# Own-token weight units moved behind a step's second half, and VectorE's next low part moved ahead of the head's decays

## The chip, the cores and the metric

The kernel runs as one program on the eight cores of one Trainium2 chip. Each core computes the output of 32 of the 256 latent tokens and needs no data of another core while it runs. The metric is the device time of the slowest core in microseconds; lower is better.

## The reference, cut to what matters

One layer of a bidirectional backbone over 256 latent tokens and 256 context tokens, width 2048. A modulated RMSNorm is followed by one wide input projection whose columns feed two token mixers. Mixer A (16 heads, key width 128) is a gated linear recurrence in raster order, mixer B (4 heads, key width 256) a gated linear attention in column-major order; both run forward and backward:

```python
f_f = lb[:A_KW] + (1.0 - lb[:A_KW]) * jax.nn.sigmoid(a_ff)      # decay of a channel and token
S_t = diag(f_t) S_{t-1} + k_t v_t^T ;  o_t = S_t^T q_t           # k_t = 1 - f_t in mixer A
y = sigmoid(m_a) * (o_a @ w_pa) + sigmoid(m_b) * (o_b @ w_pb)    # o_a, o_b normed and gated
x = x + gate * (y @ w_out) ;  return rms_norm(x, final_norm_g)
```

All inputs are fp32. A core needs the keys and decays of all 512 tokens for every head, and the other projections only for its own 32 tokens.

## The kernel before, in words

The stream of weights is 256 tiles of 128 x 2048 fp32 (1 MiB each), sent by SyncE in one fixed order through a ring of five slots (`RING`; a few further slots join late). SyncE issues the transfer of a tile when the tile that held its slot has been used up; `places()` fixes which that is.

There are two kinds of tile. A **K tile** holds the weights of one key projection over all 512 tokens. It is used in two halves. For each half ScalarE makes a rounded copy `w_hi` (`split_hi`, line 979), VectorE the remainder `w_lo` (`split_lo`, line 1237), and TensorE multiplies both with the hidden states in three products of eight tiles each: 24 matmuls, lines 843, 845 and 846 (`key_half`). `w_hi` and `w_lo` have one buffer for each half, so the high part of a half can be made once TensorE has done the same half of the step before. An **M tile** is one unit of an own-token projection: four matmuls of 32 tokens each, 128 x 512, which the profile counts as eight (`group_unit`, line 671).

The middle of the kernel is a loop of 40 steps (`K_STEPS`). Steps 0 to 7 do the second halves of mixer B's eight K tiles. Steps 8 to 39 are mixer A's: step k takes one K tile (both halves) and three units, four in steps 6 to 11, and gives the decays of one head in one direction. Even steps from 8 on have matmuls of 384 columns, odd ones of 512. After its halves and units a step has side work (`side_steps`): the 'score' matmuls of a head (line 817) in every even step, their transposition ('scT', line 782) in every odd one, eight 'lev' products of mixer B (line 792) in steps 11 to 18, the 'unperm' product (line 801) in step 20, transpositions and weighted sums 'g' (lines 706, 715) in steps 21 to 26, and 'alev' products of mixer A (line 827) from step 33 on.

TensorE, ScalarE and VectorE each have the loop written out in their own order. In iteration k, VectorE makes the low parts of both halves of step k, takes in the side work of step k - 1 (for 'lev' a long chain, `level_b`), and then runs `head_a` (lines 1491 to 1522) on the keys of step k - 1: scans that give the decayed keys of one head and direction. The 'score' matmuls at the end of an even step k wait for the `head_a` of that same VectorE iteration. ScalarE in iteration k makes both high parts of step k, takes the keys of step k - 1 out of PSUM (line 1073) and then copies side results.

In step k TensorE does the first half, `len(STEP_UNITS[k]) // 2` units (one of three, two of four), the second half, the rest of the units, and the side work. In the slot order of steps 12 to 27, the K tile of step k + 1 takes the slot of the third unit of step k - 1, the second and third unit's tiles of step k those of the first and second unit of step k - 1, and the first unit's tile of step k + 1 that of step k's own K tile. In steps 28 to 33 the K tile of step k + 1 takes the slot of the second unit of step k - 1, and for the K tiles of steps 35 to 39 it is that of the first unit of the step two before.

Of the kernel before, what the change touches and what calls it, by code (L numbers as in the profile page):

```python
# [78 lines left out]
K_STEPS = B_TILES + 2 * A_HEADS  # L79

LONG_STEPS = range(6, 12)
STEP_UNITS, _u = [], M_HEAD
# [12 lines left out]
LEV_STEP = OUT_STEP + B_TILES  # L95
# [191 lines left out]
def build_program():  # L287
# [27 lines left out]
    with ExitStack() as stack:  # L315
# [164 lines left out]
        def arrived(eng, what):  # L480
            slot, before, _ = PLACES[AT[what]]
            eng.wait_ge(raw_here[slot], 16 * (before + 1))
            return raw[slot]
# [13 lines left out]
        def after_read(eng, key):  # L497
            bank, before = USE[key]
            eng.wait_ge(bank_read[bank], before + 1)
# [121 lines left out]
        def _(pe):  # L621
            def group_unit(u):

                name, kt = M_UNITS[u]
                bank = ps_m[M_BANK[name]]
                if kt == 0:
                    if M_BEFORE[name]:
                        pe.wait_ge(m_read[M_BANK[name]], M_BEFORE[name])
                    if name in ("mod0", "mod1", "gate"):
                        pe.wait_ge(c_act_done, 1)  # L630
                    elif name == "bv":
                        for k in (KT - 2, KT - 1):
                            after_read(pe, ("gM", k))
                    elif name in ("pb", "pa", "out"):
                        after_read(pe, ({"pb": "obT", "pa": "oaT", "out": "yT"}[name],))
                    elif name == "bq":
                        pe.wait_ge(own_done, 1)
                    elif name != "ai":
                        pe.wait_ge(own_done, 2)
                elif name == "bq" and kt == KT // 4:  # L640
                    pe.wait_ge(own_done, 2)
                w = arrived(pe, ("M", u))
                if name == "ai":
                    after_read(pe, ("gaM", kt))
                    for i in range(4):
                        for j in range(4):
                            head = 4 * j + i
                            mm = pe.matmul(bank[j * OWN:(j + 1) * OWN, i * P:(i + 1) * P],  # L648
                                           g_a[kt % SUMS][:, head * OWN:(head + 1) * OWN], w[:, head * P:(head + 1) * P],
                                           start=kt == 0 and i == 0, stop=kt == KT - 1, skip_group_check=True)  # L650
                elif name == "bq":
                    for part in range(2):
                        k = 2 * kt + part
                        at = part * (UNIT // 2)
                        for j in range(4):
                            mm = pe.matmul(bank[j * OWN:(j + 1) * OWN, 0:B_DK], h_own[:, k, :],  # L656
                                           w[:, at + j * B_DK:at + (j + 1) * B_DK], start=k == 0, stop=k == KT - 1)
                else:
                    for j in range(4):
                        if name in ("mod0", "mod1"):  # L660
                            lhs = c32[:, kt, :]
                        elif name == "gate":
                            lhs = strided(cc_act, kt, [[0, OWN]])
                        elif name == "bv":
                            lhs = g_b[:, kt, j * OWN:(j + 1) * OWN]
                        elif name in ("pb", "pa", "out"):
                            at = (kt % 4) * P + (kt // 4) * OWN
                            lhs = o_t[:, at:at + OWN]
                        else:
                            lhs = h_own[:, kt, :]  # L670
                        mm = pe.matmul(bank[j * OWN:(j + 1) * OWN, :], lhs, w[:, j * CH:(j + 1) * CH],  # L671
                                       start=kt == 0, stop=kt == KT - 1)
                mm.then_inc(m_used, 1)
# [178 lines left out]
            for u in range(HALVES_AT[-1] + 1):  # L852
                if u in HALVES_AT:
                    n = HALVES_AT.index(u)
# [46 lines left out]
            for k in range(K_STEPS):  # L901
                bank = ps_k[k % 2]
                first_slot = MID if k >= B_TILES and (k - B_TILES) % 2 == 0 else 0
                dst = bank[:, 0:SLOTS - first_slot]

                if k == 1:
                    pe.wait_ge(rank_read, 1)
                elif 2 <= k < B_TILES + 2:
                    pe.wait_ge(bk_read, k - 1)
                elif k >= B_TILES + 2:  # L910
                    pe.wait_ge(k_read, k - B_TILES - 1)
                if k < B_TILES:
                    key_half(B_TILES + k, dst, 1)
                    for n, u in enumerate(STEP_UNITS[k]):
                        if n == 2:
                            decays_of(k)
                        group_unit(u)
                else:
                    for half in range(2):
                        key_half(2 * k + half, dst, half, first_slot)  # L920
                        if half == 0:
                            decays_of(k)
                        middle = len(STEP_UNITS[k]) // 2
                        for u in (STEP_UNITS[k][middle:] if half else STEP_UNITS[k][:middle]):
                            group_unit(u)
                for step in side_steps(k):
                    if step[0] != "z":
                        side(step)
# [303 lines left out]
        def _(dve):  # L1232
            def split_lo(n):
                k, half = divmod(n, 2)
                slot = PLACES[AT[("K", k)]][0]
                dve.wait_ge(hi_done, n + 1)
                dve.tensor_tensor(w_lo[half][:, :], raw[slot][:, half * (UNIT // 2):(half + 1) * (UNIT // 2)],  # L1237
                                  w_hi[half][:, :].bitcast(F32), ALU.subtract).then_inc(lo_done, 1)
# [10 lines left out]
            n = 2 * A_HEADS  # L1249
# [22 lines left out]
            for part in range(2):  # L1272
# [18 lines left out]
                for kt in range(k0, k0 + KT // 2):  # L1291
# [6 lines left out]
                    n = PARTS_EARLY + (kt - k0) // 2  # L1298
# [175 lines left out]
            def sum_in(kind, kt):  # L1474
                dve.drain()
                key = (kind + "M", kt)
                bank = bank_filled(dve, key)
                dve.tensor_copy(g_b[:, kt, :], bank[:, 0:P]).then_inc(read_of(key), 1)
# [173 lines left out]
            for k in range(K_STEPS + 1):  # L1652
                before = side_steps(k - 1) if k else []
                for n in splits(k):
                    split_lo(n)
                if 0 < k <= B_TILES:
                    keys_in(k - 1)
                for step in before:
                    kind, i = step[0], (step[1] if len(step) > 1 else None)
                    if kind == "rankP":  # L1660
                        rank_in()
                    elif kind == "pm":
                        keys_b(i)
                    elif kind == "outT":
                        scores_turned(i)
                    elif kind == "ownT":
                        own_turned()
                    elif kind == "out":
                        scores_out(i)
                    elif kind == "lev":  # L1670
                        level_b_in(i)
                        if i + 1 <= B_LEVELS:
                            level_b(i + 1)
                    elif kind == "unperm":
                        unpermuted()
                    elif kind == "alev":
                        level_a_in(*step[1:])
                        if step[2] < A_LEVELS:
                            level_a(0, step[2] + 1)
                    elif kind == "g" and i:  # L1680
                        sum_in("g", i - 1)
                if k > B_TILES:
                    head_a(k - 1 - B_TILES)
                for step in before:
                    if step[0] == "z":
                        outside_b(step[1], 0)
                        outside_b(step[1], 1)
                for step in side_steps(k) if k < K_STEPS else []:
                    if step[0] == "g" and step[1] < KT:
                        hidden_sum(step[1])  # L1690
                if k == LEV_STEP:
                    level_b(0)
                if k == EARLY_STEP:
                    level_a(0, 0)
                if k - 1 in ends:
                    group_out(ends[k - 1])
# [173 lines left out]
```

## Time and profile before

| what | value |
|---|---|
| three runs shown | 919.9 us median (905.36 to 920.51) |
| profiled execution | 902.85 us |
| span of its slowest core (core 3) | 900.4 us |
| spans of the eight cores | 892.7 to 900.4 us |
| TensorE busy in the span | 802.7 us (89%) |
| VectorE, ScalarE, GpSimd busy | 408.0, 258.5, 57.3 us |
| HBM traffic | 277.54 MB, mean 308 GB/s |

The span runs from the first to the last instruction of a core; the profiled execution's own time is 2.45 us longer. Times in rows are microseconds from the start of the span. A row of the timeline is one instruction, or several alike merged with their count; what stands in brackets is the idle time of its engine ahead of it and who ended that.

### The profile page before, as it was taken

How to read it: one execution, taken by the hardware profiler on the slowest of the kernel's cores; microseconds unless marked ns; L12 is line 12 of the kernel's file. 1: busy time of each engine (PE TensorE's matmuls, PEld its weight loads, DVE VectorE, ACT ScalarE, POOL GpSimd, SP SyncE). 2: the span in 40 equal slices, each digit the busy share in tenths (PEclk: the TensorE clock that was granted, in tenths of full speed). 3: DMA queues.
4: the chain of work that ended last, by engine and by line, in shares of the span. 5: the costliest groups of instructions: out<-in, count | busy, mean ns of one | idle time of the engine just before them, and what ended most of it. 6: DMA issues, size and time to landing. Idle time of an engine off the chain costs nothing.

```text
span 900.4 us, 15232 instructions; the slowest of 8 cores (892.7 to 900.4 us)
## 1 busy us (share of the span) xinstructions
PE 802.7 (89%) x5493; PEld 526.2 (58%) x5493; DVE 408.0 (45%) x929; ACT 258.5 (29%) x415; POOL 57.3 (6%) x64
## 2 busy tenths in 40 slices
PE   1476899998989989999999999999999996999755
PEld 0032556555637657677777777676777773677210
DVE  1205115226646677888564455344456556332001
ACT  2226116217746722212123222212322211111100
POOL 1000010202211200000000000000000012400000
PEclk9997999999989989999999999999999998999885
DMA  8999999999799998988987675799999799899995
GB/s 266 345 344 342 319 339 334 297 321 330 241 338 323 312 318 297 319 297 294 339 295 306 213 301 191 279 347 305 316 337 320 302 331 321 289 341 349 338 325 208
DMA packets 39208, 277.54 MB, mean 308 GB/s; under 512 B 4752, under 2 KB 5088, under 8 KB 5856
## 3 DMA queue, kind: packets, MB, share of 16 engines
q1 hardware_dynamic: 37152, 268.71, 86.6%
q10 hardware_dynamic: 720, 4.21, 1.4%
q0 software_dynamic: 1264, 3.66, 1.3%
q8 instruction: 45, 0.74, 0.3%
q14 instruction: 27, 0.22, 0.1%
HBM read 276.30 MB, written 0.26 MB: 307 GB/s over the span
## 4 chain that ended last, share of the span: by engine, by line
PE 70%; DMA 20%; DVE 3%; ACT 3%; issue 2%; DVEq 2%; ACTq 1%; SPq 0%; POOL 0%; POOLq 0%
DMA raw<-weights 16%; PE bank L843 14%; PE bank L671 14%; PE bank L845 13%; PE bank L846 13%; DMA raw_late<-weights 4%; PE bank L706 2%; PE bank L648 2%; PE bank L696 2%; PE bank L691 2%; PE bank L715 2%; PE bank L692 1%; PE bank L817 1%; PE bank L656 1%; PE bank L753 1%
## 5 line engine op out<-in xcount | busy, mean ns | idle before, releaser
L843 PE MATMUL bank<-h_hi,w_hi 128*128 128x512 f32 (+1 forms) x640 | 246.7, 385 | 1.7 <-DVE w_lo L1237 1.7
L845 PE MATMUL bank<-h_lo,w_hi 128*128 128x512 f32 (+1 forms) x640 | 238.0, 372 | 0.0
L846 PE MATMUL bank<-h_hi,w_lo 128*128 128x512 f32 (+1 forms) x640 | 237.8, 372 | 0.0
L1237 DVE TENSOR_TENSOR w_lo<-raw,w_hi 128x1024 fp32r<-128x1024 f32 x76 | 92.5, 1224 | 199.1 <-ACT w_hi L979 198.7
L979 ACT ACTIVATE w_hi<-raw 128x1024 fp32r<-128x1024 f32 x76 | 80.2, 1058 | 304.2 <-DMA raw<-weights 169.1
L843 PEld LDWEIGHTS bank<-h_hi,w_hi 128*128 128x128 f32 x640 | 122.2, 191 | 54.1 <-issue 39.9
L846 PEld LDWEIGHTS bank<-h_hi,w_lo 128*128 128x128 f32 x640 | 121.6, 190 | 16.3
L845 PEld LDWEIGHTS bank<-h_lo,w_hi 128*128 128x128 f32 x640 | 121.9, 190 | 14.1
L671 PE MATMUL bank<-raw,small 128*32 128x512 f32 x256 | 44.9, 786 | 49.2 <-DMA raw<-weights 38.0
L671 PE MATMUL bank<-raw,h_own 128*32 128x512 f32 x616 | 78.5, 612 | 4.5 <-DMA raw<-weights 4.5
L671 PEld LDWEIGHTS bank<-raw,small 128*32 128x32 f32 x256 | 6.5, 121 | 75.4 <-issue 75.4
L671 PEld LDWEIGHTS bank<-raw,h_own 128*32 128x32 f32 x616 | 15.0, 109 | 39.5 <-issue 39.5
L671 PE MATMUL bank<-raw,e_state 128*32 128x512 f32 x168 | 26.6, 729 | 5.8 <-DMA raw<-weights 4.0
L595 POOL TENSOR_TENSOR a_state<-a_state,b_state 128x512 f32<-128x512 f32 x16 | 20.2, 1283 | 132.6 <-ACT b_state L1108 132.6
L614 POOL TENSOR_TENSOR h_sum_a<-h_hi,h_lo 128x512 f32<-128x512 f32 x16 | 20.4, 1307 | 99.5 <-PE bank L846 82.4
L1205 ACT ACTIVATE w_hi<-bank 128x512 fp32r<-128x512 f32 x16 | 9.6, 598 | 57.1 <-PE bank L706 57.1
L617 POOL DMA_DIRECT2D e_state<-rows x4 | 2.2, 541 | 331.8 <-DVEq L1620 197.5
L1073 ACT ACTIVATE a_state<-bank 128x384 f32<-128x384 f32 (+1 forms) x32 | 17.4, 544 | 17.3 <-PE bank L846 12.1
L1703 DVE TENSOR_TENSOR w_lo<-bank,w_hi 128x512 fp32r<-128x512 f32 x16 | 11.1, 692 | 22.4 <-ACT w_hi L1205 22.1
L1521 DVE TENSOR_TENSOR a_state<-a_state 128x352 f32<-128x352 f32 (+1 forms) x32 | 18.9, 592 | 2.8 <-issue 0.4
L671 PE MATMUL bank<-raw_late,e_state 128*32 128x512 f32 x104 | 15.0, 659 | 3.9 <-DMA raw_late<-weights 3.9
L1517 DVE TENSOR_TENSOR_SCAN a_state<-a_state,cols 128x479 f32<-128x479 f32 x16 | 18.1, 1130 | 0.0
(265 smaller groups left out, 916.1 us busy)
## 6 DMA issues: line engine op xcount, KB each, us to landing
raw<-weights SPq DMA_DIRECT2D x211, 1024.0 KB, 9.6
b_state<-weights SPq DMA_DIRECT2D x21, 1024.0 KB, 10.4
raw_late<-weights SPq DMA_DIRECT2D x18, 1024.0 KB, 12.6
a_state<-weights SPq DMA_DIRECT2D x6, 1024.0 KB, 12.0
xs<-tokens ACTq DMA_DIRECT2D x4, 1024.0 KB, 23.7
e_state<-rows POOLq DMA_DIRECT2D x5, 256.0 KB, 8.7
e_state<-level_masks_b POOLq DMA_DIRECT2D x1, 448.0 KB, 9.1
perm_s<-perm POOLq DMA_DIRECT2D x1, 384.0 KB, 11.3
```

The costliest lines, as they stand in the source:

```text
L595: pool.tensor_tensor(fB[n % 2], fB[n % 2], zab[n % 2], ALU.add).then_inc(lf_ready, 1)
L614: pool.tensor_tensor(h_sum_a[:, kt, :], h_hi[:, kt, :].bitcast(F32), h_lo[:, kt, :].bitcast(F32), ALU.add).then_inc(tail_sum, 1)
L648: mm = pe.matmul(bank[j * OWN:(j + 1) * OWN, i * P:(i + 1) * P], g_a[kt % SUMS][:, head * OWN:(head + 1) * OWN], w[:, head * P:(head + 1) ...
L671: mm = pe.matmul(bank[j * OWN:(j + 1) * OWN, :], lhs, w[:, j * CH:(j + 1) * CH], start=kt == 0, stop=kt == KT - 1)
L691: pe.matmul(bank[:, :], hi, sc_hi[t], start=t == 0, stop=False)
L843: pe.matmul(dst, hi, h_hi[:, kt, first_slot:SLOTS], start=n < 2 * B_TILES and i == 0 or kt == 0, stop=False)
L845: pe.matmul(dst, hi, h_lo[:, kt, first_slot:SLOTS], start=False, stop=False)
L846: mm = pe.matmul(dst, lo, h_hi[:, kt, first_slot:SLOTS], start=False, stop=n < 2 * B_TILES and i == KT // 2 - 1 or kt == KT - 1)
L979: act.activation(w_hi[half][:, :], w[:, half * (UNIT // 2):(half + 1) * (UNIT // 2)], ACT.Copy).then_inc(hi_done, 1)
L1237: dve.tensor_tensor(w_lo[half][:, :], raw[slot][:, half * (UNIT // 2):(half + 1) * (UNIT // 2)], w_hi[half][:, :].bitcast(F32), ALU.subtra ...
L1517: dve.tensor_tensor_scan(e[:, 1:o0], f[:, 0:o0 - 1], ones(o0 - 1), 1.0, ALU.mult, ALU.mult)
L1521: dve.tensor_tensor(e[:, 0:o0], e[:, 0:o0], k[:, 0:o0], ALU.mult).then_inc(kk_read, 1)
```

## The change

In steps 8 to 39 TensorE no longer runs units between the two halves: both halves come one after the other (with mixer B's decay products, 'z', still between them in steps 8 and 9), and then all three or four units in one bunch. In VectorE's iteration k, from 11 to 38, the low part of the first half of step k + 1 is made ahead of `head_a` instead of at the start of iteration k + 1. Every wait inside `split_lo`, `split_hi`, `key_half` and `head_a` is as before, and so is the order of the weight stream and of the slots.

```diff
@@ TensorE, steps 8 to 39
                         key_half(2 * k + half, dst, half, first_slot)
                         if half == 0:
                             decays_of(k)
-                        middle = len(STEP_UNITS[k]) // 2
-                        for u in (STEP_UNITS[k][middle:] if half else STEP_UNITS[k][:middle]):
-                            group_unit(u)
+                    for u in STEP_UNITS[k]:
+                        group_unit(u)
@@ VectorE, iteration k
                 for n in splits(k):
-                    split_lo(n)
+                    if n % 2 or k <= LEV_STEP:
+                        split_lo(n)
@@ VectorE, the same iteration, after the side work of step k - 1
+                if LEV_STEP <= k < K_STEPS - 1:
+
+                    split_lo(2 * k + 2)
                 if k > B_TILES:
                     head_a(k - 1 - B_TILES)
```

`LEV_STEP` is 11, `K_STEPS` 40 and `B_TILES` 8.

## Rows read from the trace of the kernel before

**Rows 1.** The page's first line.
```profile
span 900.4 us, 15232 instructions; the slowest of 8 cores (892.7 to 900.4 us)
```

**Rows 2.** Stretches: length, busy time (count) of PE, PEld, DVE, ACT, POOL; clock; DMA.
```profile
342.65:452.08 109.43, 108.42 (x751) 78.57 (x751) 86.11 (x166) 23.55 (x32) 0.54 (x1) 1.00 0.88 310
...
584.48:664.21 79.73, 79.73 (x503) 57.35 (x503) 37.28 (x85) 20.86 (x31) 0.54 (x1) 1.00 0.92 322
```

**Rows 3.** TensorE's waits over the span: total, times, longest.
```profile
PE bank L772 <- DVE b_state L1387: 5.0, 2, 2.5
...
PE bank L817 <- DVE a_state L1522: 4.4, 1, 4.4
...
PE bank L843 <- DVE w_lo L1237: 1.7, 2, 1.0
```

**Rows 4.** Timeline of TensorE in step 28: start, duration, instruction.
```profile
588.38 0.33 PE L845 MATMUL bank<-h_lo,w_hi 128*128 128x384 f32 x1
588.56 0.34 PE L846 MATMUL bank<-h_hi,w_lo 128*128 128x384 f32 x1
...
589.82 0.45 PE L843 MATMUL bank<-h_hi,w_hi 128*128 128x384 f32 x1
590.10 0.34 PE L845 MATMUL bank<-h_lo,w_hi 128*128 128x384 f32 x1
...
594.21 1.92 PE L671 MATMUL bank<-raw,b_state 128*32 128x512 f32 x16
595.95 0.62 PE L817 MATMUL bank<-a_state 128*32 128x128 f32 x14
```

**Rows 5.** Timeline of ScalarE, VectorE and TensorE in and just before step 16.
```profile
395.82 1.06 ACT L979 ACTIVATE w_hi<-raw 128x1024 fp32r<-128x1024 f32 x1 [2.94 <-PE bank L846]
396.98 1.23 DVE L1237 TENSOR_TENSOR w_lo<-raw,w_hi 128x1024 fp32r<-128x1024 f32 x1 [1.09 <-ACT w_hi L979]
398.03 0.42 PE L843 MATMUL bank<-h_hi,w_hi 128*128 128x384 f32 x1
405.08 0.32 DVE L1491 SCALAR_TENSOR_TENSOR a_state<-a_state,cols,mask_a 128x96 f32<-128x96 f32 x1 [0.19 <-issue]
405.96 1.06 ACT L979 ACTIVATE w_hi<-raw 128x1024 fp32r<-128x1024 f32 x1 [7.31 <-DMA raw<-weights]
408.56 0.18 DVE L1522 TENSOR_TENSOR a_state<-small,a_state 128x32 f32<-128x32 f32 x1
409.96 0.62 PE L817 MATMUL bank<-a_state 128*32 128x128 f32 x14
```

**Rows 6.** SyncE's issues from 396 to 399 us, by source line.
```profile
L554 SPq DMA_DIRECT2D raw<-weights x3: 328/328/390, 396.8 to 398.3; - x3
...
DMA to landing us min/median/max: 6.3/8.1/10.3
```

**Rows 7.** Timeline of ScalarE and TensorE in steps 20, 22, 28 and 34.
```profile
462.44 2.00 ACT L979 ACTIVATE w_hi<-raw 128x1024 fp32r<-128x1024 f32 x2 [9.13 <-DMA raw<-weights]
465.22 0.64 PE L817 MATMUL bank<-a_state 128*32 128x128 f32 x14
...
488.83 1.06 ACT L979 ACTIVATE w_hi<-raw 128x1024 fp32r<-128x1024 f32 x1 [3.89 <-PE bank L846]
495.91 0.66 PE L706 MATMUL bank<-ident_s,b_state 128*128 128x128 f32 x4
...
590.16 1.06 ACT L979 ACTIVATE w_hi<-raw 128x1024 fp32r<-128x1024 f32 x1 [5.06 <-DMA raw<-weights]
...
669.40 1.06 ACT L979 ACTIVATE w_hi<-raw 128x1024 fp32r<-128x1024 f32 x1 [4.07 <-DMA raw<-weights]
677.16 0.64 PE L817 MATMUL bank<-a_state 128*32 128x128 f32 x14
```

**Rows 8.** Stretches with the granted clock, columns as in the second group.
```profile
323.10:330.00 6.90, 6.22 (x15) 4.96 (x16) 5.83 (x16) 0.28 (x1) 0.00 (x0) 0.51 0.98 361
383.00:390.00 7.00, 6.63 (x33) 4.60 (x33) 6.46 (x10) 0.00 (x0) 0.00 (x0) 1.00 0.93 315
```

## The prediction

> **What bounds the kernel now.** I read the page's head, then stretches of the loop, then TensorE's waits, then the timeline of single steps. The sum below is made against the profiled execution, 902.85 us, whose slowest core spans 900.4 [rows 1]; the median of the runs shown, 919.9, stands 1.9% above it, the lowest, 905.36, 0.3%. In the stretches from step 12 to 19 and from step 28 to 33 TensorE is busy all but 1.0 us of 189 at full clock, while VectorE is busy 86.1 of 109.4 us in the first and 37.3 of 79.7 in the second, and the DMA engines about 0.9 [rows 2]. So the loop is TensorE's own work laid end to end: it waits 1.7 us for a low part in all, 5.0 for mixer B's chain, and 4.4 behind the last step [rows 3]. Little is to be won beyond the length of that work; any new wait shows in full.
>
> **The units in one bunch.** In step 28 the matmuls of the first half start 0.18 apart, so after 588.56 the next would start at 588.74; the lone unit pushes it to 589.82 (1.08), and the first two matmuls of the second half are 0.28 apart, 0.10 more: 1.18. The two units of the bunch take 594.21 to 595.95, 0.87 each [rows 4]. A unit moved into the bunch saves 1.18 - 0.87 = 0.31 us; over the 28 steps 12 to 39 that is **-8.7**.
>
> **Steps 8 to 11.** TensorE waits 2.5 in step 10 for a mixer-B chain [rows 3] that starts with ScalarE's high part after step 9's second half. Two units (1.74 [rows 4]) no longer stand ahead of that half's end, so I take **-1.7**; bounds 0 and -6 (the whole wait, and 3.4 for the half clock that follows it, below).
>
> **The end.** Step 39's last unit now fills 0.87 of the 4.4 us behind the loop [rows 3]: **-0.9**.
>
> **The moved low part.** This decides. The low part needs ScalarE's high part, which needs step k's first half done and the K tile of step k + 1 landed. `head_a`, which before ran as soon as VectorE was free, now queues behind that wait, and the 'score' matmuls of every even step wait for it. Two DMA effects come with the bunch: three slots come free together, at the step's end, and the K tile of steps 13 to 28 stands third in that queue.
>
> Step 16 starts at 398.03. Its next K tile lets ScalarE start at 405.96, 7.93 in. From there: high part 1.06, 0.10 to VectorE (395.82 + 1.06 to 396.98), low part 1.23, 0.17 of gap, `head_a` 3.66 (405.08 to 408.56 + 0.18): done at 412.18, 14.15 in. TensorE stood at the score at 409.96, 11.93 in, and is there 0.31 sooner: it waits 14.15 - 11.62 = 2.5 us [rows 5]. That is the lower end, with the tile landing as now. Upper end: the bunch's first issue comes one unit (0.87) ahead of 396.83, at 395.96; the third tile of a bunch of three landed 10.3 after an issue at 398.3, 11.8 after the first issue at 396.8 [rows 6]. So the tile lands at 407.8, not at about 405.9: 1.9 later, a wait of 4.4. The slot order puts the tile third, so I take 4.4 for each of the four even steps 12 to 18: **+17.6** (10 to 17.6). The one wait of 1.0 us for a low part in this stretch goes: **-1.0** (step 11's 0.7 is in the line above).
>
> By the Trainium skill (DMA: Bandwidth & Descriptors, Anatomy of one DMA) a transfer costs about 2.0 us plus its bytes over 436 GB/s; an estimate from that is 4.4 us for a tile alone and 9.2 for the third of a bunch, where the row has 11.8. By it the tile would land no later than now, the waits would be 2.5 us, and the sum 7.6 us lower.
>
> Step 20 starts at 452.08 [rows 2]; its K tile comes even later, 462.44, so `head_a` ends at 462.44 + 6.22 = 468.66, against a score at 465.22 - 0.31 [rows 7]: **+3.8**.
>
> Steps 22, 24 and 26 are long, so the tile is there in time: the high part starts at 488.83 on the half's end, `head_a` would end at 495.05, the hidden sum after it (one 128 x 512 addition, half of the 1.23 that 128 x 1024 takes [rows 5]) at 495.7, and TensorE wants it at 495.91 - 0.31 = 495.6 [rows 7]: 0.1 each, **+0.3** (to 3.3, were the tile 1 us late).
>
> Steps 28, 30 and 32: start 584.48 [rows 2], high part at 590.16 [rows 7], `head_a` done at 596.38, score wanted at 595.95 - 0.31 [rows 4]: 0.7 as the lower end. Here the tile stands second of the bunch; in rows 6 the second landed 8.1 after its own issue, which came between 396.8 and 398.3, so about 9 after the first. From an issue 2.07 us ahead of the step, as for step 16 (398.03 - 395.96), that is 582.4 + 9 = 591.4, `head_a` done at 597.6, a wait of 2.0; 1.9 us later than now, as in step 16, would make it 2.6. I take 2.0: **+6.0** (2.1 to 7.8). From step 34 on the tile stands first, lands 5.2 into the step (669.40), and the level products stand ahead of the score, so nothing is added (step 34's start 664.21 [rows 2]; `head_a` would end at 675.6 and the score before was at 677.16 [rows 7]).
>
> **The clock.** After TensorE's 2.5 us idle in step 10 the next 6.9 us were granted 0.51, the 1.2 GHz level; after the 1.0 us idle ahead of 383.4 the clock stayed at 1.00 [rows 3, 8]. Half of 6.9 us is 3.4 us lost in a step that is TensorE's own. I charge it to the five waits of about 4 us: **+17.0** (0 to 27, the three of 2.0 us included).
>
> Sum: -8.7 - 1.7 - 0.9 + 17.6 - 1.0 + 3.8 + 0.3 + 6.0 + 17.0 = +32.4, so 902.85 + 32.4 = **935**.
>
> **The rivals.** A: the waits come, but the clock stays full, as after the 1.0 us wait: 32.4 - 17.0 = +15.4, 918.3. For it: inside the loop one idle is all there is to go by. Against: 2.5 us was enough there, and the waits forecast are longer. Chance 0.17. B: the tile lands no later than now (the queue drains faster than in rows 6) and the clock stays full: 10 + 3.8 + 0.3 + 2.1 - 12.3 = +3.9, 906.8; chance 0.14. The estimate from the Trainium skill (DMA: Bandwidth & Descriptors, Anatomy of one DMA) leads to B's landing. C ends on the other side: the K tile lands early enough that the moved low part is over before `head_a` is due. Place: ScalarE's wait at 405.96. For a score at 11.62 in, the high part must start by 11.62 - 6.22 = 5.4, so the tile must land 2.5 us sooner than in row 405.96; steps 22 to 26 and 34 show such landings, the four steps 12 to 18 don't, and the change gives the tile no earlier slot. Then only the savings are left: -8.7 - 1.0 - 1.7 - 0.9 = -12.3, 890.6. Chance 0.07.
>
> **How the numbers follow.** The forecast, waits followed by the half level, has 0.62; with short waits it is 902.85 + 3.9 + 17 = 924, with all upper ends 902.85 + 49 = 952. The range starts at B, 906, and ends at 955, which is 952 and the 0.3% between the profile and the lowest run; C and a little above are left out. This kernel's measurement tells about 2%, 18 us, from no change. Slower by that: nearly all of the forecast and half of A, which lies near the line: 0.69. Within: the rest of A, B, most of C: 0.29. Faster: 0.02, since all savings together reach it only with steps 8 to 11 at their bound.
>
> **What would show it.** Right: TensorE waiting at L817 for VectorE's L1522 in steps 12 to 20, 2.5 to 4.4 us each, VectorE idle ahead of L1237 with L1491 behind it, ScalarE's wait for the K tile of steps 13 to 19 ending 8 to 10 us into the step, and the clock at 0.5 for some 7 us after each wait. The bunch is right if L671 stands as one row of 24 for about 2.6 us and no unit between halves. Wrong: no wait at L817, or K tiles landing 5 us in, which is C; waits with clock 1.00 throughout are A; a tail behind step 39 that is not about 0.9 us shorter, counted from the last second half, breaks that line.

## The result, and the profile after

The changed kernel takes 960.33 us in the median of 4 runs (952.93 to 964.99), the kernel before 914.77 beside it: a ratio of 1.058, 95% interval 1.055 to 1.061, so 5.8% slower. Some executions of either kernel fall in a slower state of the chip, as two of the four of the kernel before did (919.9 and 920.51), and the ratio leaves such runs out. The direction was forecast, the size was not: 935 was predicted, and 960 lies above the range's upper end of 955. The profiled execution took 961.48 us. Its slowest core is core 6, the other seven span 938.6 to 947.7; the trace of before is that of core 3. Steps are therefore compared one by one, and no verdict rests on the difference of the two spans. Rows and steps of the changed kernel are those of core 6 unless another core is named; it is also the slowest in two of the other three runs (950.3 and 956.5).

The page of the changed kernel: its first line, TensorE's busy time, and the chain that ended last by engine.

```profile
span 958.8 us, 15232 instructions; the slowest of 8 cores (938.6 to 958.8 us)
...
PE 815.8 (85%) x5493; PEld 551.0 (57%) x5493; DVE 410.0 (43%) x929; ACT 257.7 (27%) x415; POOL 57.6 (6%) x64
...
PE 50%; DMA 32%; DVE 8%; ACT 3%; issue 3%; DVEq 3%; ACTq 1%; SPq 1%; POOL 0%; POOLq 0%
```

TensorE's busy time rose by 13 us with the same count of instructions; the clock further down goes with that. The rest of the loss is idle time. TensorE's waits (total, times, longest), against [rows 3]:

```profile
PE bank L817 <- DVE a_state L1521: 34.9, 9, 6.6
...
PE bank L706 <- DVE b_state L1586: 10.1, 3, 4.2
PE bank L792 <- DVE b_state L1427: 6.1, 1, 6.1
```

(Numbers of lines in this part of the program are one lower than before: L1521 is the L1522 of [rows 3], L978 is L979, L1236 is L1237.) The score's wait was 4.4 us, all of it behind the loop; now it is 34.9, of which 30.4 lie in the loop. The other two lines are new: hidden sums, and step 11's first level product.

Stretches of the changed kernel, columns as in [rows 2]: steps 12 to 19; steps 28 to 33; the 6.5 us before step 15's bunch gives up its slots; 7 us around the end of step 16's wait.

```profile
349.37:481.39 132.02, 115.22 (x751) 86.45 (x751) 88.97 (x168) 23.80 (x33) 0.54 (x1) 0.91 0.68 242
...
636.47:724.61 88.14, 81.22 (x502) 60.02 (x503) 35.09 (x83) 21.29 (x30) 0.00 (x0) 0.96 0.86 300
...
404.00:410.50 6.50, 6.50 (x37) 4.43 (x39) 4.38 (x13) 2.03 (x2) 0.00 (x0) 1.00 0.01 4
...
428.10:435.10 7.00, 5.45 (x25) 4.19 (x26) 6.45 (x11) 0.28 (x1) 0.00 (x0) 0.51 0.99 380
```

Steps 12 to 19 last 132.0 us where they lasted 109.4, and TensorE is idle for 16.8 of them instead of 1.0 [rows 2]. The third line shows that this is no lack of bandwidth: for 6.5 us the DMA engines are busy 0.01, because no slot is free. SyncE's waits from 396 to 414 show it: for 13.1 us it waits for the matmuls of a unit (L671) to use up a slot.

```profile
SPq L541 <- PE bank L671: 14.1, 3, 13.1
```

Then four tiles are asked for at once. The last line of the stretches is the granted clock behind a wait: 0.51, the 1.2 GHz level, as in [rows 8].

Step 16 in the timeline of ScalarE, VectorE and TensorE (the step starts with the row at 412.42), to set beside [rows 5], and with it SyncE's issues from 410 to 413, as in [rows 6]:

```profile
412.42 0.42 PE L843 MATMUL bank<-h_hi,w_hi 128*128 128x384 f32 x1
...
420.94 2.78 PE L671 MATMUL bank<-raw,h_own 128*32 128x512 f32 x24
...
423.18 2.00 ACT L978 ACTIVATE w_hi<-raw 128x1024 fp32r<-128x1024 f32 x2 [10.15 <-DMA raw<-weights]
424.34 1.23 DVE L1236 TENSOR_TENSOR w_lo<-raw,w_hi 128x1024 fp32r<-128x1024 f32 x1 [5.28 <-ACT w_hi L978]
425.73 0.32 DVE L1490 SCALAR_TENSOR_TENSOR a_state<-a_state,cols,mask_a 128x96 f32<-128x96 f32 x1 [0.16 <-issue]
...
429.21 0.19 DVE L1521 TENSOR_TENSOR a_state<-small,a_state 128x32 f32<-128x32 f32 x1
...
429.65 1.08 PE L817 MATMUL bank<-a_state 128*32 128x128 f32 x14 [5.49 <-DVE a_state L1521]
```

```profile
L554 SPq DMA_DIRECT2D raw<-weights x4: 328/447/750, 410.4 to 412.9; - x4
...
DMA to landing us min/median/max: 5.9/9.3/13.3
```

This is the chain that the prediction drew, link by link: ScalarE waits for the K tile, the low part waits for ScalarE, `head_a` stands behind it, the score waits for `head_a`. ScalarE starts 10.8 us into the step (7.9 before) and 12.8 us after the bunch's first issue (11.8 forecast). The bunch is one row of 24.

Step 24, in the same view, and the issues of the bunch ahead of it:

```profile
568.60 2.09 ACT L978 ACTIVATE w_hi<-raw 128x1024 fp32r<-128x1024 f32 x2 [7.04 <-DMA raw<-weights]
...
569.76 1.22 DVE L1236 TENSOR_TENSOR w_lo<-raw,w_hi 128x1024 fp32r<-128x1024 f32 x1 [8.29 <-ACT w_hi L978]
...
574.63 0.18 DVE L1521 TENSOR_TENSOR a_state<-small,a_state 128x32 f32<-128x32 f32 x1
574.73 1.89 DVE L1586 TENSOR_TENSOR b_state<-h_hi,h_lo 128x512 f32<-128x512 f32 x3
...
575.66 1.08 PE L706 MATMUL bank<-ident_s,b_state 128*128 128x128 f32 x4 [3.42 <-DVE b_state L1586]
```

```profile
L554 SPq DMA_DIRECT2D raw<-weights x4: 327/410/1199, 554.9 to 557.9; - x4
...
DMA to landing us min/median/max: 6.5/10.6/13.0
```

The step starts at 560.94. The tile that the prediction took to be there in time comes 7.7 us into it, 13.7 us after the bunch's first issue, and the hidden sums take over the wait.

How late it comes differs from core to core. Core 0 of the same execution, whose step 24 starts at 545.50: ScalarE's row, and the wait for the hidden sums in all three steps.

```profile
550.75 1.06 ACT L978 ACTIVATE w_hi<-raw 128x1024 fp32r<-128x1024 f32 x1 [4.63 <-DMA raw<-weights]
...
PE bank L706 <- DVE b_state L1586: 5.6, 3, 2.6
```

There the tile comes 5.2 us into the step, and the step lasts 17.38 us instead of core 6's 22.32. On cores 0 to 5 the tile of step 24 comes 5.2 to 5.6 us in; only core 7 is as late as core 6 (8.0).

Step 11, in the same view:

```profile
340.17 2.00 ACT L978 ACTIVATE w_hi<-raw 128x1024 fp32r<-128x1024 f32 x2 [12.87 <-DMA raw<-weights]
...
341.33 1.23 DVE L1236 TENSOR_TENSOR w_lo<-raw,w_hi 128x1024 fp32r<-128x1024 f32 x1 [14.54 <-ACT w_hi L978]
...
346.43 0.18 DVE L1521 TENSOR_TENSOR a_state<-small,a_state 128x32 f32<-128x32 f32 x1
346.75 1.23 DVE L1427 TENSOR_TENSOR b_state<-b_state 128x1024 f32<-128x1024 f32 x1
...
348.23 1.08 PE L792 MATMUL bank<-b_state,small 128*32 128x128 f32 x16 [6.12 <-DVE b_state L1427]
```

VectorE is idle for 14.54 us ahead of the first moved low part. Only after it come `head_a` and the first operation of mixer B's level chain, for which step 11's first level product waits.

### The profile page after: what moved, and what is told of

The parts are those of the page before. It is cut to its first block, busy times and chain, and to the rows that moved or that the text cites. A ratio compares the mean times of both kernels' runs of the same rounds, so it can differ in the third digit from the quotient of the medians.

```text
span 958.8 us, 15232 instructions; the slowest of 8 cores (938.6 to 958.8 us)
## 1 busy us (share of the span) xinstructions
PE 815.8 (85%) x5493; PEld 551.0 (57%) x5493; DVE 410.0 (43%) x929; ACT 257.7 (27%) x415; POOL 57.6 (6%) x64
## 4 chain that ended last, share of the span: by engine, by line
PE 50%; DMA 32%; DVE 8%; ACT 3%; issue 3%; DVEq 3%; ACTq 1%; SPq 1%; POOL 0%; POOLq 0%
DMA raw<-weights 29%; PE bank L671 9%; PE bank L843 9%; PE bank L845 8%; PE bank L846 8%; DMA raw_late<-weights 3%; DVE w_lo L1236 2%; PE bank L648 2%; PE bank L696 2%; PE bank L706 1%; PE bank L691 1%; ACT w_hi L978 1%; DVE a_state L1516 1%; PE bank L692 1%; PE bank L817 1%
## 5 line engine op out<-in xcount | busy, mean ns | idle before, releaser
L843 PE MATMUL bank<-h_hi,w_hi 128*128 128x512 f32 (+1 forms) x640 | 248.7, 389 | 0.0
L845 PE MATMUL bank<-h_lo,w_hi 128*128 128x512 f32 (+1 forms) x640 | 242.2, 378 | 0.0
L846 PE MATMUL bank<-h_hi,w_lo 128*128 128x512 f32 (+1 forms) x640 | 241.3, 377 | 0.0
L1236 DVE TENSOR_TENSOR w_lo<-raw,w_hi 128x1024 fp32r<-128x1024 f32 x76 | 92.7, 1223 | 257.9 <-ACT w_hi L978 256.8
L978 ACT ACTIVATE w_hi<-raw 128x1024 fp32r<-128x1024 f32 x76 | 79.3, 1056 | 305.0 <-DMA raw<-weights 159.7
L843 PEld LDWEIGHTS bank<-h_hi,w_hi 128*128 128x128 f32 x640 | 125.6, 196 | 29.1 <-issue 13.6
L846 PEld LDWEIGHTS bank<-h_hi,w_lo 128*128 128x128 f32 x640 | 124.6, 195 | 17.2
L845 PEld LDWEIGHTS bank<-h_lo,w_hi 128*128 128x128 f32 x640 | 125.3, 196 | 15.3
L671 PE MATMUL bank<-raw,small 128*32 128x512 f32 x256 | 44.2, 778 | 51.2 <-DMA raw<-weights 39.9
L671 PE MATMUL bank<-raw,h_own 128*32 128x512 f32 x616 | 74.4, 603 | 4.3 <-DMA raw<-weights 4.3
L671 PEld LDWEIGHTS bank<-raw,small 128*32 128x32 f32 x256 | 6.6, 121 | 76.2 <-issue 76.2
L817 PE MATMUL bank<-a_state 128*32 128x128 f32 x224 | 14.1, 351 | 34.9 <-DVE a_state L1521 34.9
L671 PEld LDWEIGHTS bank<-raw,h_own 128*32 128x32 f32 x616 | 16.6, 109 | 42.6 <-issue 42.6
L817 PEld LDWEIGHTS bank<-a_state 128*32 128x32 f32 x224 | 8.5, 133 | 39.6 <-issue 39.3
L671 PE MATMUL bank<-raw,e_state 128*32 128x512 f32 x168 | 24.3, 682 | 4.4 <-DMA raw<-weights 2.4
L706 PE MATMUL bank<-ident_s,b_state 128*128 128x128 f32 x64 | 12.4, 327 | 10.9 <-DVE b_state L1586 10.1
L715 PE MATMUL bank<-small,b_state 128*128 128x128 f32 x128 | 21.4, 324 | 0.0
```

The costliest lines, as they stand in the source:

```text
L706: mm = pe.transpose(bank[:, t * P:(t + 1) * P], h_sum[:, t * P:(t + 1) * P], ident[:, :])
L715: mm = pe.matmul(bank[:, 0:P], hT[kt % 2][:, t * P:(t + 1) * P], sc_b[:, t, :], start=t == 0, stop=t == TILES - 1)
L817: mm = pe.matmul(bank[t * OWN:(t + 1) * OWN, 0:P], q_dir[:, d, :], ext[d][:, at], start=d == 0 or t == 0, stop=d == 1)
L843: pe.matmul(dst, hi, h_hi[:, kt, first_slot:SLOTS], start=n < 2 * B_TILES and i == 0 or kt == 0, stop=False)
L845: pe.matmul(dst, hi, h_lo[:, kt, first_slot:SLOTS], start=False, stop=False)
L846: mm = pe.matmul(dst, lo, h_hi[:, kt, first_slot:SLOTS], start=False, stop=n < 2 * B_TILES and i == KT // 2 - 1 or kt == KT - 1)
```

## The experiments

Theory: the moved low part puts `head_a`, and in steps 11 and 22 to 26 the work behind it, after a K tile that lands late, and the bunch makes it land later; each wait is followed by a stretch at the lower clock. Rival 1: the bunch alone does the harm, because all slots come free late. Rival 2: VectorE's new order does it whenever the tile lands. All ratios are against the kernel before, on the same chip.

**The bunch alone.** The first hunk of the diff, nothing else.

> Only the units are bunched; VectorE's order is that of before. Theory (the moved low part holds head_a back behind the landing of the K tile; the bunch only adds to that by making the tile third in the queue): no wait at the score (L817), the K tile of steps 13 to 19 lands about 9.7 us into the step, its low part is ready near 12.2, just when TensorE wants it, so 0 to 0.5 us of wait in even steps against 0.31 saved in every step: ratio to before 0.985 to 1.000. Rival 1 (the bunch is the cost: the late tile starves TensorE itself, whatever VectorE's order): TensorE waits 2 to 4 us for the low part (L843) in each even step of 12 to 32, half clock behind it, ratio 1.02 to 1.04.

Measured: 908.35 us, ratio 1.0029 (1.0006 to 1.0051). Step 16 of it (start: a transposition's end at 406.1), timeline of TensorE and ScalarE:

```profile
406.06 0.33 PE L782 MATMUL bank<-ident_s,sc_turn 128*128 128x128 f32 x1
...
416.35 2.00 ACT L978 ACTIVATE w_hi<-raw 128x1024 fp32r<-128x1024 f32 x2 [9.58 <-DMA raw<-weights]
...
417.71 0.62 PE L817 MATMUL bank<-a_state 128*32 128x128 f32 x14
```

and its waits:

```profile
PE bank L843 <- DVE w_lo L1236: 8.4, 5, 3.3
...
PE bank L817 <- DVE a_state L1521: 4.6, 1, 4.6
```

The K tile comes 10.2 us into the step, nearly as late as in the changed kernel (10.8), and the score waits for nothing: the only score wait is the one behind the loop. So rival 1's lateness is real, and alone it costs little. But the gain I expected is missing too. Steps 21 to 38 are 0.35 to 0.40 us shorter each (12.80 to 12.43 in steps 36 and 38; 0.74 in step 24), steps 10, 12, 13 and 20 are 2.3, 4.8, 1.0 and 2.4 longer: there the late tile now holds up TensorE itself, at L843 for the low part or at a unit.

**The low part alone.** The two VectorE hunks, nothing else.

> Only the low part is moved; units stand in both halves as before. Theory: the K tile lands as before (about 7.9 us into steps 12 to 18), head_a ends 14.2 in against a score at 11.9: waits of 2.2 us in four steps, near 3.5 in step 20 and near 0.5 in steps 28 to 32, the 6 us at step 11's first level product, and 2 to 3 us of half clock behind each wait over 2 us: 20 to 35 us in all, ratio 1.02 to 1.04. Rival 1 (the bunch is the cost): ratio 0.995 to 1.005. Rival 2 (VectorE is simply short of time, the tile has no part in it): ratio about that of both parts together, 1.05 to 1.06.

Measured: 939.0, ratio 1.034 (1.026 to 1.043). Its waits:

```profile
PE bank L817 <- DVE a_state L1522: 21.9, 7, 4.9
...
PE bank L792 <- DVE b_state L1428: 3.6, 1, 3.6
```

Steps 22, 24 and 26 last 17.02, 17.04 and 14.89 us (16.68, 17.04 and 14.89 before): without the bunch the tile is in time there, as the prediction said. Steps 14 to 20 pay, on this run's slowest core more than expected: the score waits 4.1, 5.0, 2.3 and 4.5 us there (2.2 expected, 3.5 in step 20), and step 12's not at all. The tile came 9.5 and 10.6 us into steps 14 and 16 (7.7 and 7.9 before), though nothing was bunched; on core 0 of the same run it came 8.4 and 6.3 us in. So a late tile is not the bunch's doing alone. +0.3% and +3.4% make +3.7%; some two of the 5.8 points, one to three by this run's interval, arise only where both are done. By steps, the changed kernel is 14.4 us longer than this one in steps 22, 24 and 26 and 2.9 in step 11; its other seven cores are 2.4 to 6.4 us longer in those three steps.

**Both, with the K tile sent first.** From step 12 on a step's K tile stands two places earlier in the stream (three for that of step 12), right behind the first unit of the step before, so that it takes the slot that comes free first:

```diff
-    elif _k > B_TILES:
+    elif B_TILES < _k <= 11:
         STREAM.append(("K", _k))
 ...
         STREAM.append(("M", _u))
+        if _u == STEP_UNITS[_k][0] and 11 <= _k < K_STEPS - 1:
+            STREAM.append(("K", _k + 1))
```

> Both parts of the change, and from step 12 on the K tile of step k + 1 is sent two places earlier in the stream, so that it is the first of the bunch instead of the third. Theory: it lands 4 to 5 us into the step, the moved low part waits only for the first half, waits at the score shrink to under 1 us (VectorE's level chain is then the bound in steps 12 to 18), the 6 us of step 11 stay: ratio 0.99 to 1.01. Rival 2 (VectorE short of time, head_a late whatever the tile does): waits of 3 us and more stay at L817, ratio over 1.03.

Measured: 907.96, ratio 1.0032 (1.0015 to 1.0049). Its waits (two lines longer, so L819 is the score, L673 a unit, L980 the high part), and ScalarE's row in step 16, which starts at 403.31:

```profile
PE bank L673 <- DMA raw<-weights: 53.8, 31, 4.7
...
PE bank L819 <- DVE a_state L1523: 5.3, 3, 4.6
...
407.84 1.06 ACT L980 ACTIVATE w_hi<-raw 128x1024 fp32r<-128x1024 f32 x1 [3.91 <-PE bank L848]
```

VectorE's order is that of the changed kernel. ScalarE starts 4.5 us into the step, on the end of the half and no longer on the tile, and the score waits 0.7 us in the loop instead of 30.4. Steps 14, 16 and 18 last 12.91, 12.85 and 12.11 us (17.44, 18.24, 18.85 in the changed kernel). Rival 2 falls, and the theory's first half stands: it is the K tile's landing that decides. The bunch's gain is lost here in steps 10, 12 and 20, which are 2.2, 4.3 and 3.7 us longer than before, mostly at units whose tiles come late.

**The kernel before, with the K tile sent first.** The same edit of the stream, neither part of the change.

> The kernel before with nothing but the K tile sent two places earlier from step 12 on. Theory: TensorE waits for no K tile in the kernel before but once (1.0 us in step 14), so the ratio is 0.997 to 1.002, and what the sixth kernel gains comes from the bunch. Rival (the late K tiles already cost time before): ratio under 0.995.

Measured: 906.24, ratio 0.9991 (0.9960 to 1.0022). The order of the stream alone does nothing, so in the run with both parts it is not a gain of its own that hid the waits.

**The bunch, VectorE's order of before, K tile first.** The first hunk and the edit of the stream.

> Bunched units, VectorE's order of before, the K tile sent first of the bunch. Theory: the savings of the bunch alone, 0.31 in each of 28 steps and the shorter chain of steps 9 and 10, nothing waits: ratio 0.98 to 0.99, faster than before. Rival 1 (the bunch starves TensorE): units or low parts waited for, ratio 1.00 or more.

Measured: 906.67, ratio 1.0014 (0.9995 to 1.0033). Missed: no score wait in the loop, 0.36 less in nearly every step, but steps 10, 12 and 20 are 2.3, 4.8 and 6.4 us longer, in steps 12 and 20 at units whose own tiles now come late. The bunch's gain is lost to the same ring of five slots by another door.

**Both, the move one iteration later.** It starts with step 13's low part, so that step 11 has the old order:

```diff
-                    if n % 2 or k <= LEV_STEP:
+                    if n % 2 or k <= LEV_STEP + 1:
 ...
-                if LEV_STEP <= k < K_STEPS - 1:
+                if LEV_STEP < k < K_STEPS - 1:
```

> Both parts, but the low part is moved from VectorE's iteration 12 on instead of 11. Theory (step 11 lost 5 us because the moved low part held back the head's decays and, behind them, the first level product): the 6.1 us wait at L792 and the half clock behind it go, ratio to before 0.005 to 0.008 lower than that of the whole change (1.058), the rest unchanged. Rival (step 11 is long because of the bunch of four units and late tiles): the step keeps its length and the ratio stays within 0.003 of 1.058.

Measured: 960.78, ratio 1.057 (1.052 to 1.063), no gain. The score's waits in it:

```profile
PE bank L817 <- DVE a_state L1521: 44.7, 9, 9.4
```

Step 11 is 17.50 us instead of 24.02, and step 12's score waits 9.4 us instead of 0.5. The wait only moved: the tiles are as late, and the first moved low part pays, wherever it stands. So step 11 is no place of its own; it took the wait that the prediction had charged to step 12.

**Both, TensorE kept at work.** Ahead of the score in steps 14, 16, 18 and 20, 18 to 26 products go into a bank that nobody reads, so that most of the wait is work. This adds work and takes none away:

```diff
+                    if step[0] == "score" and k in FILL:
+                        pe.wait_ge(bank_read["g"], B_TILES)
+                        for _ in range(FILL[k]):
+                            pe.matmul(ps["g"][:, :], h_hi[:, 0, 0:P], h_hi[:, 0, :], start=True, stop=True)
```

> Both parts, and TensorE does 18, 21, 24 and 26 needless products of 128 x 512 into an unused bank (0.23 us each, 4 to 6 us) in steps 14, 16, 18 and 20 just ahead of the score, where it only waits otherwise. Theory (each long wait is followed by the half clock): the clock stays at full behind these four, steps 15, 17, 19 and 21 go from 16.8, 16.4, 15.5 and 20.1 us to about 14.3, 14.3, 14.0 and 18.2, and the whole is 8 to 10 us shorter than the change, though it does more work. Rival (the odd steps are long for late tiles or low parts): no change or some us longer.

Measured: 949.43, ratio 1.048 (1.045 to 1.051), one point less than the change without the extra work. Stretches around the scores of steps 14 and 16, which start at 397.92 after 2.35 us of idle time and at 432.89 after 1.75:

```profile
396.00:403.00 7.00, 5.08 (x27) 3.98 (x28) 6.17 (x9) 0.28 (x1) 0.54 (x1) 0.76 0.96 315
430.00:437.00 7.00, 5.25 (x36) 3.92 (x34) 6.46 (x14) 0.28 (x1) 0.00 (x0) 1.00 1.01 334
```

Behind the idle of 1.75 us the clock stays at 1.00, where the changed kernel had 0.51; behind that of 2.35 us it falls for a part of the stretch (0.76). Steps 17, 19 and 21 last 14.35, 14.05 and 18.17 us (16.35, 15.53, 20.11) as expected, step 15 only 15.91 (16.77; 14.3 expected). The lower clock behind the waits is a real part of the loss. The one point does not measure it, though: on the two slowest cores 8.7 us of the difference lie in steps 22 to 27, which have no extra products. In the mean of the eight cores, steps 12 to 21 lose 21.9 us against before, those of the changed kernel 26.3.

**A part of the bunch, K tile first.** VectorE's order of before, the edit of the stream, and the bunch in steps 13 to 17 and from 21 on, outside the steps that lost by it:

```diff
-                        middle = len(STEP_UNITS[k]) // 2
+                        middle = 0 if k >= 13 and k not in (18, 19, 20) else len(STEP_UNITS[k]) // 2
```

> VectorE's order of before; units in one bunch only in steps 13 to 17 and 21 to 39 (24 steps), in both halves as before in steps 8 to 12 and 18 to 20, where the bunch made the units' own tiles late; the K tile is sent two places earlier from step 12 on. Theory: 0.37 us saved in each of 24 steps, 8.9 us, and no new wait: ratio 0.988 to 0.994. Rival (what the bunch saves comes back as waits for tiles elsewhere): ratio 0.998 to 1.005.

Measured: 902.65, ratio 0.9958 (0.9918 to 0.9997). Better than before, but less than expected; in the profile step 16 alone took 16.87 us, behind units whose tiles were late.

**The bunch from step 21 on.** Stream and VectorE as before:

```diff
-                        middle = len(STEP_UNITS[k]) // 2
+                        middle = 0 if k >= 21 else len(STEP_UNITS[k]) // 2
```

> The bunch in steps 21 to 39 only, everything else as in the kernel before. Theory (a unit moved behind the second half is worth 0.36 us in every step, as in steps 28 to 39 of the bunch alone, where 12.80 us became 12.44; what that kernel lost again it lost in steps 10 to 20, behind tiles that came late): 19 x 0.36 = 6.8 us less, a ratio of 0.990 to 0.995, and no wait of TensorE in steps 21 to 39 that the kernel before does not have. Rival (the DMA engines, busy about 0.9 in that stretch, take the gain back as waits for tiles in the same steps): 0.998 to 1.005, with waits at L673 or L843 behind a transfer.

Measured: 898.98, ratio 0.9932 (0.9905 to 0.9959), the best of all. Step 28, timeline of TensorE, to set beside [rows 4]:

```profile
589.89 0.34 PE L846 MATMUL bank<-h_hi,w_lo 128*128 128x384 f32 x1
590.16 1.07 PE L671 MATMUL bank<-b_state 128*32 128x512 f32 x8
591.04 1.90 PE L671 MATMUL bank<-raw,b_state 128*32 128x512 f32 x16
592.76 0.62 PE L817 MATMUL bank<-a_state 128*32 128x128 f32 x14
```

Step 21 starts at 465.88 (465.79 before), step 38 at 714.33 (720.62 before): 6.4 us in 17 steps, 0.38 each. The stretch from 583 to 733 of the same run, columns as in [rows 2]:

```profile
583.00:733.00 150.00, 149.77 (x1050) 114.29 (x1049) 79.90 (x182) 36.83 (x52) 0.88 (x2) 1.00 0.99 329
```

The DMA engines are busy 0.99 there and TensorE all but 0.2 us, its one new wait for a low part. The rival, that the transfers would take the gain back, falls.

## Why the prediction was half right

The steps of both traces, set side by side, give the sum anew. For each step from 12 to 38 the bunch is put at 0.36; what the step lasted beyond its old length less that, and beyond its waits, is put down to the clock.

| term | predicted | measured |
|---|---|---|
| ahead of step 8 | 0 | +1.4 |
| bunch, steps 12 to 39 (measured: to 38) | -8.7 | -9.7 |
| steps 8 to 11 | -1.7 | +5.3 |
| score waits, steps 12 to 20 | +21.4 | +23.4 |
| old wait in step 14 | -1.0 | -1.0 |
| hidden-sum waits, steps 22 to 26 | +0.3 | +10.1 |
| score waits, steps 28 to 32 | +6.0 | +6.9 |
| clock (measured: what is left) | +17.0 | +22.1 |
| the end (measured: from step 39 on) | -0.9 | -0.1 |
| sum | +32.4 | +58.4 |

The first measured line has no cause in the change that a run showed: the spread of step 8's start in the other kernels is as large (274.7 in the low part alone, 276.9 in the bunch alone).

The sum is that of core 6, which set the time. From step 8 to step 39 it lost 56.9 us against the same core before, the other seven 40.5 to 47.2. Of the 26 us by which the forecast was short, 10 to 16 are therefore this core's own, most of it in steps 22 to 27 (13.7 us, 1.6 to 5.4 on the others). Why its tiles came so late there no run shows.

**The bunch.** Right in kind, mis-sized low: steps without a wait (13, 23, 25, 29, 34 to 38) are 0.36 to 0.39 shorter, not 0.31. The rows of one step under-read what the lone unit costs.

**Steps 8 to 11.** This step failed. I costed the bunch's two units there and carried the moved low part only from step 12's score on. But the move begins in VectorE's iteration 11, where `level_b` stands behind `head_a`: 6.1 us in step 11. The mechanism was in the prediction; its first place was not. Step 12's score, charged with 4.4, then waited 0.5, and the run with the move one iteration later showed that these are one wait. Nor did the wait in step 10 go: that step is 0.7 longer.

**Score waits in steps 14 to 20.** Right in place and kind, a little low: 4.7, 5.5, 6.1 and 6.6 us against 4.4 (steps 14 to 18) and 3.8. The late term is the tile's landing: 12.8 us after the bunch's first issue, not 11.8. Step 20's 3.8 was read from the old landing at 462.44, as if the bunch did not delay that tile too. My estimate from the Trainium skill (DMA: Bandwidth & Descriptors, Anatomy of one DMA), where the fit is for single transfers on GpSimd's path, was 9.2 us for the third tile of a bunch. SyncE's transfers in steps 16 and 24 have 12.8 and 13.7, so on this point the measurement decides against the estimate, and rival B, to whose landing it led, falls.

**Steps 22, 24 and 26.** This is the step that failed most. "The tile is there in time" was read from a row of the kernel before [rows 7], although the same prediction had made the tile later in step 16 by bunching the slots. The bunch does the same here, and four issues follow each other. The low part alone shows no such wait; the bunch alone has the tile 6.1 us into step 24 (ScalarE starts at 534.87, the step at 528.81), 4.5 being [rows 7]'s place for the high part. Together they give 2.5, 3.4 and 4.2 us of waits, each with a stretch of lower clock. On the other seven cores the three waits make 4.1 to 6.8 us together, not 10.1: the term fails there too, by less. I had one new landing time and used it for one kind of step only.

**Steps 28 to 32.** Right: 1.6, 2.4 and 2.9 against 2.0 each. From step 34 on nothing is added, as said; there the tile stands first, which is rival C's case and holds nowhere else.

**The clock.** Right in kind; rival A, a full clock, falls with the rows at 0.51 and with the run in which TensorE was kept at work. The size was wrong in both directions. The waits of steps 14 to 20 cost 3.0, 2.6, 2.1 and 3.0 us each, not 3.4 (2.5, 2.0, 1.5 and 1.9 of that in the step behind), since part of each 6.8 us at the lower level fell on the end of the wait. But more waits than the five were long enough: behind step 11's, step 12 lost 1.9, and steps 22 to 33 lost 9.4, for which nothing was charged. In all 64.9 us between 300 and 800 us ran at about 0.5, against 13.7 before.

**The end.** Wrong by its 0.8: the unit does fill the place, but the wait behind the loop is 4.6 here and in every run with the bunch, not 3.5. From the last product of the second half, TensorE reaches the score after 8.36 us (802.75 to 811.11), before after 7.32 (745.46 to 752.78). VectorE's chain ends last there, and one operation of `head_a` takes 1.0 us more in it, before and after:

```profile
749.30 0.36 DVE L1495 TENSOR_SCALAR a_state<-a_state,cols 128x288 f32<-128x288 f32 x1
...
806.61 1.38 DVE L1494 TENSOR_SCALAR a_state<-a_state,cols 128x288 f32<-128x288 f32 x1
```

That operation takes 1.38 us in every run that bunches step 39's units and 0.36 to 0.37 in the runs that do not. What lengthens it stays open.

**Left open.** Why the third and fourth tile of a bunch need 13 us was not taken apart further: one core's queue and the draw of the other seven cores on the same memory were not separated, nor why the landings differ between the cores.

## What to carry to other kernels

When a change moves the release of several buffers to one moment, take the transfers' new landing times once, from a row of a bunch, and carry them through every step that consumes such a tile, also where the old trace shows the consumer waiting for something else. An operation moved ahead of others on an in-order engine puts its own wait in front of all of them: list who stands behind it in every iteration, the first included. Bunch like work only where what it releases late is not needed soon: here that was 19 of 32 steps, and doing it there alone gained 0.7%, where doing it in all 32 steps lost 0.3% and both parts everywhere lost 5.8%.

## What the runs showed of the hardware

- With every slot of the ring in use the DMA engines stood at a share of 0.01 for 6.5 us while TensorE worked, and the four 1 MiB transfers issued then landed 5.9 to 13.3 us after their issues.
- TensorE's clock fell to 0.51 behind waits of 4.7 to 6.6 us, for about 7 us, and also behind one of 2.48 (step 22: about 3.5 us). In the low part alone it fell for only about 3.5 us behind waits of 4.1 and 5.0 us (0.51 from 425.5 to 429.0). Behind 1.61 us (step 28) and 1.75 us in the run with extra products it stayed at 1.00.
- A unit (matmuls of 32 tokens) between the two halves of a K tile costs 0.34 to 0.41 us more than the same unit beside its like, in 16 of the 18 steps from 21 to 38 of the last run (step 24: 0.74, where a wait of 0.34 went too; step 30: 0.07, where a new one of 0.2 came).
